# Four norms of a two-layer trunk: roots, transposes, a spread row and a branch sum are moved

## The chip, the cores and the metric

One core of a Trainium2 chip runs the whole kernel. The metric is the device time of one execution in microseconds (us); before the change it is 1823.37 us, the median of three runs (1820.4 to 1825.62). Engines are named as the profile names them: PE (TensorE, matrix multiply), PEld (its weight load), DVE (VectorE), ACT (ScalarE), POOL (GpSimd) and SP (the queue that issues the weight DMAs).

## The reference

```python
cond = silu(c)
for l in range(2):
    mod = cond @ w_ada[l] + b_ada[l]                 # six rows of 1024
    h = rms_norm(x, norm_mix_g[l]) * (1.0 + sc_m) + sh_m
    x = x + g_m * token_mixers(h, ...)               # four mixers A, B, C, D:
    #   merged = sum over b of sigmoid(h @ w_gate_b) * (mixer_b(h) @ w_branch[b]);  merged @ w_out
    h = rms_norm(x, norm_ffn_g[l]) * (1.0 + sc_f) + sh_f
    x = x + g_f * moe_ffn(h, ...)                    # router, shared expert, top 2 of 16 experts
```

x has 512 rows (tokens) of 1024 float32 features. `rms_norm` divides a row by the root of its mean square plus 1e-6.

## The kernel before, in words

The 512 tokens lie in four tiles of 128 partitions, t = 0 to 3, and x stays in SBUF as `x_res`. Every large product is made of three matmuls (`three`, L454 to L456): a float32 operand is split into a high part, rounded to fp32r, and a low part, the remainder. For a weight piece of 128x2048 the high part is an ACT copy (`high_until`, L926), the low part a POOL subtraction in four instructions of 512 columns (`low_until`, L1862). Two high and two low buffers alternate, so a piece's high waits for the last matmul of the piece two before it. Each engine runs one list of instructions in the order in which the program writes it and waits for the others by semaphores. No planner is used: the order is written by hand.

There are four norms, one ahead of the mixers and one ahead of the experts in each layer. They are written below as (layer, w), with w = 0 ahead of the mixers and w = 1 ahead of the experts. In each:

- `norm` on ACT squares tile t with a sum (L951). DVE makes the mean and adds epsilon (L1259), ACT takes the root (L955), DVE makes the reciprocal (L1262) and scales the tile into `merged` (L1263, `norm_tile`). ACT takes the root of tile t after the square of tile t + 2, as its list has it.
- `turn_h` on PE waits for all four scaled tiles. Then it transposes feature chunk by feature chunk (c = 0 to 7, four 128x128 transposes to a chunk, L472) into four PSUM banks `pj0` to `pj3` in turn.
- `norm_features` on DVE applies scale and shift to a chunk (L1271), ACT copies its high part (L963), and DVE subtracts for the low part (L1324). With w = 1 POOL makes the low part of the odd chunks (L1902). With w = 0 the chunk lies in one of three buffers, so that chunk c waits for the low part of chunk c - 3.
- With w = 0 the projection of mixer A follows. Its first half (weight piece "in A 0") needs the low parts of chunks 0 to 3, its second half ("in A 1") the rest. With w = 1 the router follows, on all eight chunks, and its result decides which rows go to which expert.

In `norm` the high of the next weight piece comes after the last root: "in A 0" with w = 0; with w = 1 that of "sh_up", the second piece of the shared expert ("sh_gate", the first, is made at the end of `output`).

Between the mixers and norm (l, 1) lie `branch` for D and `output`. In `branch` PE makes eight products (t, n) of 128x512 in two groups of four banks, DVE multiplies each with its gate (L1551), and for D as for B and C POOL adds the result into `merged` (L1891). `output` on PE waits for the last of these sums, transposes `merged` (L695), and multiplies with `w_out` in two halves of the output columns, n = 0 and 1. For each tile DVE multiplies by the mixer's gate row (L1576) and adds to x (L1580). After the second half PE spreads the row of the experts' gate over all partitions (`spread_row`, L738, into the banks `sc0` and `sc1`), and ACT copies it out (L942) after its last root.

Ahead of norm (0, 0) DVE and POOL weigh the first modulation weights. The four `norm_tile` calls stand between DVE's last-but-one and last reduction of them (L1289), whose sums PE needs (L491) before it may turn.

Of the kernel before, what the change touches and what calls it, by code (L numbers as in the profile page):

```python
# [24 lines left out]
ALU = mybir.AluOpType  # L25
# [6 lines left out]
P = 128  # L32
# [165 lines left out]
def trunk(nc, inp, out, known, stop=None, dbg=None):  # L198
# [21 lines left out]
    with ExitStack() as ctx:  # L220
# [37 lines left out]
        rstd = sb("rstd", [P, NT])  # L258
        st = sb("st", [P, 48])
# [21 lines left out]
        past = sb("past", [P, NT, N_EXP])  # L281
# [88 lines left out]
        def affine(w, c):  # L370

            return features[:, c, :] if w else logit[c % 3][:]

# [68 lines left out]
        def _(pe):  # L442
# [21 lines left out]
            def turn_h(l, w):  # L464

                for c in range(KC):
                    if c == 0:
                        for t in range(NT):
                            pe.wait_ge(*af("xn_ready", (l, w, t)))
                    dst = open_bank(f"pj{c % 4}", ("xnT", l, w, c))  # L470
                    for t in range(NT):
                        mm = nc.tensor.transpose(dst[:, t * P:(t + 1) * P], merged[:, t, c * P:(c + 1) * P], ident)  # L472
                    mm.then_inc(*ev(f"pj{c % 4}_full", ("xnT", l, w, c)))
# [215 lines left out]
            def output(l):  # L689
                for c in range(KC):  # L690
                    if c == 0:
                        pe.wait_ge(*af("merged_ready", (l, D, NT - 1, 1)))
# [4 lines left out]
                for n in range(2):  # L697
                    for k2 in range(2):
# [6 lines left out]
                        for t in range(NT):  # L705
# [7 lines left out]
                            elif t == NT - 1:  # L713
                                mm.then_inc(*ev("w_used", q))

# [150 lines left out]
            for l in range(DEPTH):  # L866
# [29 lines left out]
                spread_row(l, "out")  # L896
# [11 lines left out]
        def _(act):  # L908
# [36 lines left out]
            def norm(l, w):  # L945
                table(SQRT_SET)
                for i in range(NT + 2):
                    if i < NT:
                        if (l, w) != (0, 0):
                            act.wait_ge(*af("x_ready", (l, w, i)))  # L950
                        nc.scalar.activation(merged[:, i, :], x[:, i, :], ACT.Square, accum_out=ssq[:, i:i + 1]).then_inc(  # L951
                            *ev("square_sum", (l, w, i)))
                    if i > 1:
                        act.wait_ge(*af("mean_square", (l, w, i - 2)))
                        nc.scalar.activation(rstd[:, i - 2:i - 1], rstd[:, i - 2:i - 1], ACT.Sqrt).then_inc(  # L955
                            *ev("root", (l, w, i - 2)))
                if w:
                    spread_row(l, "out", g_bc)
                q = q_of["sh_gate", l, 0] if w else q_of["in", l, (A, 0, 512, 0)]
                high_until(q + w)  # L960
                for c in range(KC):
                    act.wait_ge(*af(f"pj{c % 4}_free", ("xnT", l, w, c)))
                    nc.scalar.activation(hT_hi[:, c, :], affine(w, c), ACT.Copy).then_inc(*ev("h_high", (l, w, c)))  # L963
# [149 lines left out]
            def output(l):  # L1113
# [8 lines left out]
                for k in range(4):  # L1122
                    high_until(q_of["out", l, (0, 0)] + k + 1)

# [94 lines left out]
            act.wait_ge(*af("small_loaded", 0))  # L1219
            for l in range(DEPTH):  # L1220
# [30 lines left out]
        def _(dve):  # L1251
# [5 lines left out]
            def norm_tile(l, w, t):  # L1257
                dve.wait_ge(*af("square_sum", (l, w, t)))
                nc.vector.tensor_scalar(rstd[:, t:t + 1], ssq[:, t:t + 1], 1.0 / D_MODEL, EPS, ALU.mult, ALU.add).then_inc(  # L1259
                    *ev("mean_square", (l, w, t)))  # L1260
# [5 lines left out]
            def norm_features(l, w):  # L1266
                for c in range(KC):
                    dve.wait_ge(*af(f"pj{c % 4}_full", ("xnT", l, w, c)))
                    if c >= 3 and w == 0:
                        dve.wait_ge(*h_low_done(l, w, c - 3))  # L1270
                    nc.vector.tensor_scalar(affine(w, c), bank[f"pj{c % 4}"][:], aff[:, 8 * w + c:8 * w + c + 1],  # L1271
                                            mod[:, l, 24 * w + c:24 * w + c + 1], ALU.mult, ALU.add).then_inc(
                        *ev(f"pj{c % 4}_free", ("xnT", l, w, c)))
# [814 lines left out]
```

## Time and profile before

| | |
|---|---|
| median of three runs | 1823.37 us |
| profiled execution | 1824.03 us, of which its span is 1822.2 us |
| PE busy | 1601.8 us, 88% of the span |
| DVE busy | 1051.0 us, 58% |
| POOL busy | 846.5 us, 46% |
| ACT busy | 741.3 us, 41% |
| mean granted PE clock | 0.951 of full speed |

In a row of a timeline the first number is the start in us from the beginning of the span, the second the time taken; then engine, source line, operation, what is written from what, the shape, and a count where several are merged. The bracket says how long the engine stood idle before it and what ended that.

### The profile page before, as it was taken

The numbers are of one execution on the slowest core, as the hardware profiler recorded it, in microseconds if no ns is written. First come the engines' busy times: TensorE is split into PE (matmuls) and PEld (weight loads), VectorE is DVE, ScalarE is ACT, GpSimd is POOL, SyncE is SP. The second block draws the span as 40 slices with busy tenths as digits, with TensorE's granted clock in tenths as the row PEclk, the third lists the DMA queues.
The fourth block names the chain that finished last, engine by engine and source line by source line (L and its number), as shares of the span: only waits on it lengthen the run. The fifth ranks groups of instructions, "written<-read, shape, count | busy, mean of one in ns | idle before, by whom it ended". The sixth has DMA issues, their size and how long they took to land.

```text
span 1822.2 us, 23336 instructions
## 1 busy us (share of the span) xinstructions
PE 1601.8 (88%) x8880; PEld 1349.4 (74%) x8880; DVE 1051.0 (58%) x1794; ACT 741.3 (41%) x1035; POOL 846.5 (46%) x599
## 2 busy tenths in 40 slices
PE   5799998899999989999649999978999998899992
PEld 5687786678777768888538878766877776888881
DVE  5426548646666464777551444755465465477774
ACT  1323245433332242767333334553342224267660
POOL 2354455455575534444244435425547354434441
PEclk9999999999999998999879999889999999999996
DMA  8244354245554237899453233222332322889994
GB/s 290 70 137 146 125 150 151 84 139 177 171 157 143 69 114 267 313 382 379 167 182 93 84 117 90 85 72 87 118 120 92 116 70 72 292 289 382 382 361 163
DMA packets 249212, 314.25 MB, mean 172 GB/s; under 512 B 8448, under 2 KB 196480, under 8 KB 249088
## 3 DMA queue, kind: packets, MB, share of 16 engines
q1 hardware_dynamic: 231568, 255.38, 42.7%
q10 hardware_dynamic: 12368, 38.35, 5.5%
q0 software_dynamic: 5152, 18.88, 2.9%
q8 instruction: 76, 1.25, 0.3%
q14 instruction: 48, 0.39, 0.1%
HBM read 268.54 MB, written 44.04 MB: 172 GB/s over the span
## 4 chain that ended last, share of the span: by engine, by line
PE 53%; DVE 22%; POOL 7%; DMA 7%; ACT 6%; issue 5%; ACTq 1%; SPq 1%; DVEq 0%; POOLq 0%
PE pj L454 13%; PE pj L456 13%; PE pj L455 13%; PE ov L625 4%; DVE hT_lo L1690 4%; ACT hT_hi L926 3%; POOL w_lo L1862 2%; DMA raw<-in_w_in 2%; PE tr L617 2%; DVE val L1761 2%; POOL merged L1891 2%; DVE hT_lo L1714 2%; PE sc L609 2%; ACT w_hi L926 1%; DVE w_lo L1690 1%
## 5 line engine op out<-in xcount | busy, mean ns | idle before, releaser
L454 PE MATMUL pj<-w_hi,hT_hi 128*128 128x256 f32 (+3 forms) x1744 | 615.7, 353 | 23.9 <-POOL w_lo L1858 11.9
L1862 POOL TENSOR_TENSOR w_lo<-raw,w_hi 128x512 fp32r<-128x512 f32 (+2 forms) x304 | 391.5, 1321 | 468.4 <-ACT w_hi L926 468.4
L456 PE MATMUL pj<-w_hi,hT_lo 128*128 128x256 f32 (+3 forms) x1744 | 594.5, 341 | 0.0
L455 PE MATMUL pj<-w_lo,hT_hi 128*128 128x256 f32 (+3 forms) x1744 | 594.4, 341 | 0.0
L454 PEld LDWEIGHTS pj<-w_hi,hT_hi 128*128 128x128 f32 x1744 | 335.5, 192 | 80.9 <-POOL w_lo L1858 16.2
L456 PEld LDWEIGHTS pj<-w_hi,hT_lo 128*128 128x128 f32 x1744 | 333.9, 191 | 36.9
L455 PEld LDWEIGHTS pj<-w_lo,hT_hi 128*128 128x128 f32 x1744 | 334.9, 192 | 32.0 <-issue 0.5
L926 ACT ACTIVATE w_hi<-raw 128x2048 fp32r<-128x2048 f32 (+2 forms) x94 | 178.3, 1897 | 200.7 <-PE pj L456 136.1
L1850 POOL TENSOR_TENSOR raw<-raw,cond 128x512 f32<-128x512 f32 x160 | 168.0, 1074 | 108.3 <-DMA raw<-in_w_ada 108.3
L1310 DVE TENSOR_REDUCE ada_part<-raw 128x128 f32<-128x1024 f32 x80 | 158.8, 1986 | 3.8 <-POOL raw L1850 3.8
L1069 ACT ACTIVATE logit<-logit,mneg 128x128 f32<-128x128 f32 (+1 forms) x96 | 54.0, 563 | 217.7 <-DVE mneg L1494 217.6
L625 PE MATMUL ov<-val,probT 128*128 128x64 f32 x640 | 97.8, 285 | 29.1 <-DVE probT L1511 21.0
L625 PEld LDWEIGHTS ov<-val,probT 128*128 128x128 f32 x640 | 86.9, 198 | 38.3 <-DVE probT L1511 27.5
L1858 POOL TENSOR_TENSOR w_lo<-gate,w_hi 128x2048 fp32r<-128x2048 f32 x11 | 52.6, 4783 | 76.4 <-ACT w_hi L926 76.4
L1525 DVE TENSOR_SCALAR qn<-ov,rinv 128x64 f32<-128x64 f32 x96 | 27.2, 284 | 96.0 <-PE ov L625 94.5
L1891 POOL TENSOR_TENSOR merged<-merged,gate 128x512 f32<-128x512 f32 x48 | 59.9, 1284 | 36.7 <-DVE gate L1551 36.7
L454 PE MATMUL pj<-w_hi,oT_hi 128*128 128x512 f32 x160 | 70.0, 438 | 2.5 <-DVE proj L1725 2.5
L455 PE MATMUL pj<-w_lo,oT_hi 128*128 128x512 f32 x160 | 67.7, 423 | 0.0
L456 PE MATMUL pj<-w_hi,oT_lo 128*128 128x512 f32 x160 | 67.5, 422 | 0.0
L1858 POOL TENSOR_TENSOR w_lo<-raw,w_hi 128x2048 fp32r<-128x2048 f32 x9 | 43.4, 4819 | 51.1 <-ACT w_hi L926 51.1
L454 PE MATMUL pj<-hT_hi,oT_hi 128*128 128x512 f32 x136 | 55.6, 409 | 11.0 <-DVEq L151 5.7
L617 PE MATMUL tr<-const,logit 128*128 128x128 f32 x320 | 61.6, 291 | 1.2 <-ACT logit L1076 1.2
(322 smaller groups left out, 2590.8 us busy)
## 6 DMA issues: line engine op xcount, KB each, us to landing
raw<-in_w_in SPq DMA_DIRECT2D x48, 1024.0 KB, 6.2
raw<-in_w_ada SPq DMA_DIRECT2D x80, 512.0 KB, 4.0
y_rows<-val ACTq DMA_DIRECT2D x34, 512.0 KB, 6.9
x_rows<-mask SPq DMA_DIRECT2D x23, 512.0 KB, 7.9
raw<-in_e_up SPq DMA_DIRECT2D x11, 1024.0 KB, 13.8
gate<-in_e_up SPq DMA_DIRECT2D x11, 1024.0 KB, 14.3
gate<-in_e_gate SPq DMA_DIRECT2D x10, 1024.0 KB, 13.7
merged<-in_e_down SPq DMA_DIRECT2D x10, 1024.0 KB, 12.3
```

Of the source, the lines that this page charges most:

```text
L454: nc.tensor.matmul(dst, sta[0], mov[0], start=first, stop=False)
L455: nc.tensor.matmul(dst, sta[0], mov[1], start=False, stop=False)
L456: return nc.tensor.matmul(dst, sta[1], mov[0], start=False, stop=final)
L617: mm = nc.tensor.transpose(dst[:, s * P:(s + 1) * P], logit[u % 3][:, s * P:(s + 1) * P], ident)
L625: mm = nc.tensor.matmul(dst[:, 0:HD], probT[:, s * P:(s + 1) * P], val[b % 2][:, s, h * HD:(h + 1) * HD], start=s == 0, stop=s == t)
L926: nc.scalar.activation(whi(p), raws(p), ACT.Copy).then_inc(*ev("w_high", p))
L1310: nc.vector.tensor_reduce(ada_part[:], rawp(q).rearrange("p (k n) -> p n k", k=KC), AX.X, ALU.add).then_inc(*ev("ada_summed", q))
L1690: nc.vector.tensor_tensor(wlo(q), raws(q), whi(q).bitcast(F32), ALU.subtract).then_inc(*ev("w_low_by_dve", q))
L1850: ins = nc.gpsimd.tensor_tensor(w[:, k:k + 4], w[:, k:k + 4], cond[:, k:k + 4].unsqueeze(2).to_broadcast([P, 4, P]), ALU.mult)
L1858: ins = nc.gpsimd.tensor_tensor(wlo(p), raws(p), whi(p).bitcast(F32), ALU.subtract)
L1862: ins = nc.gpsimd.tensor_tensor(wlo(p)[:, i:i + n], raws(p)[:, i:i + n], whi(p)[:, i:i + n].bitcast(F32), ALU.subtract)
L1891: nc.gpsimd.tensor_tensor(m, m, g, ALU.add).then_inc(*ev("merged_ready", (l, b, t, n)))
```

## The change

```diff
@@ turn_h on PE, all four norms
-                for c in range(KC):
-                    if c == 0:
-                        for t in range(NT):
-                            pe.wait_ge(*af("xn_ready", (l, w, t)))
-                    dst = open_bank(f"pj{c % 4}", ("xnT", l, w, c))
-                    for t in range(NT):
+                for t in range(NT):
+                    pe.wait_ge(*af("xn_ready", (l, w, t)))
+                    for c in range(KC):
+                        name = feature_bank(c)          # pj0 pj1 pj2 pj3 sc0 sc1 tr ov
+                        dst = bank[name] if t else open_bank(name, ("xnT", l, w, c))
                         mm = nc.tensor.transpose(dst[:, t * P:(t + 1) * P], merged[:, t, c * P:(c + 1) * P], ident)
-                    mm.then_inc(*ev(f"pj{c % 4}_full", ("xnT", l, w, c)))
+                        if t == NT - 1:
+                            mm.then_inc(*ev(name + "_full", ("xnT", l, w, c)))
@@ output on PE
-                        pe.wait_ge(*af("merged_ready", (l, D, NT - 1, 1)))
+                        pe.wait_ge(*af("mixed", (l, NT - 1, 1)))
...
+                    if n == 0:
+                        spread_row(l, "out")           # was called after output
@@ norm on ACT
-                for i in range(NT + 2):
...
-                if w:
-                    spread_row(l, "out", g_bc)
                 q = q_of["sh_gate", l, 0] if w else q_of["in", l, (A, 0, 512, 0)]
-                high_until(q + w)
+                for i in range(NT):
+                    if i == NT - 1:
+                        high_until(q)
+                    if (l, w) != (0, 0):
+                        act.wait_ge(*af("x_ready", (l, w, i)))
+                    step(nc.scalar.activation(merged[:, i, :], x[:, i, :], ACT.Square, accum_out=ssq[:, i:i + 1]),
+                         ("ssq", l, w, i))
+                    nc.scalar.activation(rstd[:, i:i + 1], ssq[:, i:i + 1], ACT.Sqrt, scale=1.0 / D_MODEL, bias=eps[:]).then_inc(
+                        *ev("root", (l, w, i)))
+                high_until(q + 1)
...
                 for c in range(KC):
-                    act.wait_ge(*af(f"pj{c % 4}_free", ("xnT", l, w, c)))
-                    nc.scalar.activation(hT_hi[:, c, :], affine(w, c), ACT.Copy).then_inc(*ev("h_high", (l, w, c)))
+                    if by_act(c):                       # odd c
+                        name = feature_bank(c)
+                        act.wait_ge(*af(name + "_full", ("xnT", l, w, c)))
+                        act.wait_ge(*af("factors", (l, w)))
+                        if c >= 3 and w == 0:
+                            act.wait_ge(*h_low_done(l, w, c - 3))
+                        nc.scalar.activation(affine(w, c), bank[name][:], ACT.Identity, scale=aff[:, 8 * w + c:8 * w + c + 1],
+                                             bias=mod[:, l, 24 * w + c:24 * w + c + 1]).then_inc(
+                            *ev(name + "_free", ("xnT", l, w, c)))
+                        high(c - 1)
+                        high(c)
@@ output on ACT
-                for k in range(4):
+                for k in range(3):
                     high_until(q_of["out", l, (0, 0)] + k + 1)
+                spread_row(l, "out", g_bc)
@@ norm_tile on DVE
-                dve.wait_ge(*af("square_sum", (l, w, t)))
-                nc.vector.tensor_scalar(rstd[:, t:t + 1], ssq[:, t:t + 1], 1.0 / D_MODEL, EPS, ALU.mult, ALU.add).then_inc(
-                    *ev("mean_square", (l, w, t)))
                 dve.wait_ge(*af("root", (l, w, t)))
@@ norm_features on DVE: the scale and shift only for even c, the rest as it was
@@ branch on DVE
+                        if b == D:
+                            m = merged[:, t, n * 512:(n + 1) * 512]
+                            if (t, n) == (0, 0):
+                                dve.wait_ge(*af("merged_ready", (l, C, NT - 1, 1)))
+                            dve.wait_ge(*af(name + "_free", ("br", l, b, t, n)))
+                            nc.vector.tensor_tensor(m, m, g, ALU.add).then_inc(*ev("mixed", (l, t, n)))
@@ POOL
-                    if b == A:
+                    if b in (A, D):
                         continue
```

Beside these, `eps` is a new column set by DVE at the start, which ACT waits for once, `past` moves into the first `logit` buffer, and the scale column (`factors`) has its own semaphore, which ACT waits for too.

## Rows read from the trace of the kernel before

**Rows 1.** The page, shares of the chain that ended last, by engine.
```profile
PE 53%; DVE 22%; POOL 7%; DMA 7%; ACT 6%; issue 5%; ACTq 1%; SPq 1%; DVEq 0%; POOLq 0%
```

**Rows 2.** Timeline of DVE, norm (0, 0): first tile's steps, then the last reduction.
```profile
42.34 0.15 DVE L1259 TENSOR_SCALAR rstd<-ssq 128x1 f32<-128x1 f32 x1
42.76 0.16 DVE L1262 RECIPROCAL rstd<-rstd 128x1 f32<-128x1 f32 x1 [0.27 <-ACT rstd L955]
...
47.48 3.71 DVE L1289 TENSOR_REDUCE gate<-qT 128x256 f32<-128x2048 f32 x1
```

**Rows 3.** Landing of the piece in A 0 of layer 0, issued at 27.36.
```profile
DMA to landing us min/median/max: 11.2/11.2/11.2
```

**Rows 4.** Timeline of PE, from norm (0, 0) into the projection.
```profile
52.69 6.53 PE L472 MATMUL pj<-const,merged 128*128 128x128 f32 x32 [0.43 <-DVE mod L1296]
60.15 0.47 PE L454 MATMUL pj<-w_hi,hT_hi 128*128 128x512 f32 x1 [0.93 <-DVE hT_lo L1324]
...
74.91 0.51 PE L454 MATMUL pj<-w_hi,hT_hi 128*128 128x512 f32 x1 [3.37 <-POOL w_lo L1862]
```

**Rows 5.** Timeline of DVE, first features of norm (0, 0).
```profile
53.89 1.59 DVE L1271 TENSOR_SCALAR logit<-pj,aff,mod 128x512 f32<-128x512 f32 x2 [0.45 <-PE pj L472]
55.40 0.69 DVE L1324 TENSOR_TENSOR hT_lo<-logit,hT_hi 128x512 fp32r<-128x512 f32 x1
```

**Rows 6.** Timeline of POOL; then stretch 75.0 to 78.8, third last number the granted clock.
```profile
69.89 10.00 POOL L1862 TENSOR_TENSOR w_lo<-raw,w_hi 128x512 fp32r<-128x512 f32 x8 [16.47 <-ACT w_hi L926]
...
75.00:78.80 3.80, 3.80 (x11) 2.93 (x12) 0.00 (x0) 0.00 (x0) 3.80 (x4) 0.58 0.73 238
```

**Rows 7.** DVE adding to x, and POOL's weight low at that time.
```profile
644.74 1.56 DVE L1580 TENSOR_TENSOR x_res<-x_res,gate 128x512 f32<-128x512 f32 x1
...
643.21 5.52 POOL L1862 TENSOR_TENSOR w_lo<-raw,w_hi 128x512 fp32r<-128x512 f32 x4 [5.86 <-ACT w_hi L926]
```

**Rows 8.** Other DVE lines by duration in ns: least, median, most.
```profile
L1556 DVE TENSOR_SCALAR aux<-const,mod x32: 277/280/1329, 586.9 to 1483.2; 128x128 f32<-128x128 f32 x32
...
L1316 DVE SCALAR_TENSOR_TENSOR aff<-mod,cols x4: 860/1108/4857, 52.6 to 1469.1; 128x8 f32<-128x8 f32 x4
```

**Rows 9.** Timeline of PE, the spread row after the output of layer 0.
```profile
652.14 1.95 PE L738 MATMUL sc<-aux,const 128*128 128x128 f32 x16
```

**Rows 10.** Timeline of ACT, weight high and first feature high of norm (0, 1).
```profile
659.26 1.91 ACT L926 ACTIVATE w_hi<-raw 128x2048 fp32r<-128x2048 f32 x1
661.61 0.63 ACT L963 ACTIVATE hT_hi<-gate 128x512 fp32r<-128x512 f32 x1 [0.44 <-DVE gate L1271]
```

**Rows 11.** Timeline of DVE, norm (0, 1): last output tile, last norm tile, features.
```profile
653.15 0.68 DVE L1576 TENSOR_TENSOR gate<-pj,proj 128x512 f32<-128x512 f32 x1
...
658.63 0.75 DVE L1263 TENSOR_SCALAR merged<-x_res,rstd 128x1024 f32<-128x1024 f32 x1
660.77 1.66 DVE L1271 TENSOR_SCALAR gate<-pj,aff,mod 128x512 f32<-128x512 f32 x2 [1.38 <-PE pj L472]
```

**Rows 12.** Timeline of POOL, last feature low of norm (0, 1).
```profile
669.44 1.28 POOL L1902 TENSOR_TENSOR hT_lo<-gate,hT_hi 128x512 fp32r<-128x512 f32 x1 [0.82 <-ACT hT_hi L963]
```

**Rows 13.** Norm (1, 0): ACT's last square; landing of in A 0, issued at 921.52.
```profile
927.64 1.06 ACT L951 ACTIVATE merged<-x_res 128x1024 f32<-128x1024 f32 x1 [3.53 <-DVE x_res L1774]
...
DMA to landing us min/median/max: 6.7/6.7/6.7
```

**Rows 14.** Timeline of PE, first matmul of the projection of layer 1.
```profile
941.17 0.48 PE L454 MATMUL pj<-w_hi,hT_hi 128*128 128x512 f32 x1 [1.66 <-DVE hT_lo L1324]
```

**Rows 15.** Branch D and output of layer 0: DVE, POOL's sums, then PE.
```profile
590.23 2.78 DVE L1551 SCALAR_TENSOR_TENSOR gate<-gate,pj 128x512 f32<-128x512 f32 x4 [0.61 <-PE pj L456]
595.82 2.78 DVE L1551 SCALAR_TENSOR_TENSOR gate<-gate,pj 128x512 f32<-128x512 f32 x4 [2.81 <-PE pj L456]
...
593.25 9.93 POOL L1891 TENSOR_TENSOR merged<-merged,gate 128x512 f32<-128x512 f32 x8
...
603.24 1.97 PE L695 MATMUL pj<-const,merged 128*128 128x128 f32 x16 [3.65 <-POOL merged L1891]
```

More of the change, by code:

```diff
@@ L258, in trunk @@
         rstd = sb("rstd", [P, NT])
+        eps = sb("eps", [P, 1])
         st = sb("st", [P, 48])
@@ L280, in trunk @@
         blk_i = sb("blk_i", [P, EXTRA + 1], I32)
-        past = sb("past", [P, NT, N_EXP])
+        past = logit[0][:, 0:NT * N_EXP].rearrange("p (t e) -> p t e", t=NT)
         rows_i = sb("rows_i", [P, 2, NT], I32)
@@ L372, in affine, with by_act, feature_bank @@
             return features[:, c, :] if w else logit[c % 3][:]
+        def by_act(c):
+            return c % 2 == 1
+        def feature_bank(c):
+            return ("pj0", "pj1", "pj2", "pj3", "sc0", "sc1", "tr", "ov")[c]
         def by_pool(w, c):
@@ L895, in _ @@
                     return
-                spread_row(l, "out")
                 turn_h(l, 1)
@@ L946, in norm @@
                 table(SQRT_SET)
-                for i in range(NT + 2):
[L948 to L956, printed above, removed]
@@ new lines, in norm, with high @@
+                high_until(q + 1)
+                def high(c):
+                    act.wait_ge(*af(feature_bank(c) + "_free", ("xnT", l, w, c)))
+                    nc.scalar.activation(hT_hi[:, c, :], affine(w, c), ACT.Copy).then_inc(*ev("h_high", (l, w, c)))
+                for c in range(KC):
+                    if by_act(c):
[9 more added lines that the diff above has]
+                        high(c)
@@ L1219, in _ @@
             act.wait_ge(*af("small_loaded", 0))
+            act.wait_ge(*af("zeros", 0))
             for l in range(DEPTH):
@@ L1267, in norm_features @@
                 for c in range(KC):
[L1268 to L1273, printed above, removed]
+                    if not by_act(c):
+                        name = feature_bank(c)
+                        dve.wait_ge(*af(name + "_full", ("xnT", l, w, c)))
+                        if c >= 3 and w == 0:
+                            dve.wait_ge(*h_low_done(l, w, c - 3))
+                        nc.vector.tensor_scalar(affine(w, c), bank[name][:], aff[:, 8 * w + c:8 * w + c + 1],
+                                                mod[:, l, 24 * w + c:24 * w + c + 1], ALU.mult, ALU.add).then_inc(
+                            *ev(name + "_free", ("xnT", l, w, c)))
                     if c >= 1:
@@ L1315, in factors @@
                 g = (COL_GMIX, COL_GFFN)[w]
-                step(nc.vector.scalar_tensor_tensor(
+                nc.vector.scalar_tensor_tensor(
                     out=aff[:, 8 * w:8 * w + 8], in0=mod[:, l, 24 * w + 8:24 * w + 16], scalar=1.0,
-                    in1=cols[:, l, g:g + 8], op0=ALU.add, op1=ALU.mult), ("aff", l, w))
+                    in1=cols[:, l, g:g + 8], op0=ALU.add, op1=ALU.mult).then_inc(*ev("factors", (l, w)))
+                dve.wait_ge(*af("factors", (l, w)))
             def h_low(l, w, c):
@@ L1777, in ffn @@
                         norm_tile(l + 1, 0, t - 2)
+            nc.vector.memset(eps[:], EPS)
             nc.vector.memset(mask[:], 0.0).then_inc(*ev("zeros", 0))
```

## The prediction

> **What bounds the kernel now.** I read the page first: the chain that ended last lies on PE for 53% and on DVE for 22% of the span [rows 1]. So a change pays where PE stands still. Then I read the timelines around the four norms and the two outputs, engine by engine, since a wait of PE there is ended by a different engine each time. At norm (0, 0) PE begins to turn at 52.69, once DVE's last reduction (47.48, 3.71 us) has given it the last sums, and begins the projection at 60.15; after the first half of it PE stands for 3.37 us until POOL's low of "in A 1" is there at 74.91 [rows 2, 4]. At norm (0, 1) the fourth scaled tile is ready at 658.63 + 0.75 = 659.4, the first chunk comes to DVE at 660.77, and the last low part is done at 669.44 + 1.28 = 670.7 [rows 11, 12]; that lets the router go, and all that follows hangs on the router. Norm (1, 0) lets the projection start at 941.17 [rows 14]. In branch D, PE waits 3.65 us for POOL's eight sums [rows 15]. (1, 1) repeats (0, 1), and the second branch D the first; I count them double.
>
> The sum is made against the profiled execution, 1824.03 us, of which 1822.2 is span. The median of three runs is 1823.37, so 0.7 lower; I add the sum of the differences to the median. What a measurement of this kernel can tell from no change is about 0.3%, 5.5 us.
>
> **The removed round trip.** A tile of `norm_tile` takes (47.48 - 42.34) / 4 = 1.29 us, of which 0.42 (42.34 to 42.76) are the mean and the wait for ACT's root [rows 2]. With the root made ahead on ACT a tile costs 0.87 us. Taken alone, this gives 4 x 0.42 = 1.7 us at norm (0, 0).
>
> **The price that decides: POOL's weight lows now lie under DVE's scaling.** A piece's low is four POOL instructions of 10.00 / 8 = 1.25 us [rows 6]. Before, the low of "in A 0" came after the norm tiles. Now ACT makes the high before the last square. A DVE subtraction of two 128x512 operands in SBUF takes 0.69 us alone [rows 5], and its add to x, of the same shape, 1.56 while POOL makes a low: asked for at 644.74, with POOL at work since 643.21 in steps of 1.26, it ends at 646.30, so it ran for 0.69 us from 645.6, where POOL's second instruction ended [rows 7]. So DVE waits for the end of the POOL instruction that is running, and I let them alternate. No row shows the scaling itself (L1263) beside POOL. The nearest is L1556, the same operation from SBUF to SBUF with 128 elements: median 280 ns, up to 1329 ns, so the wait strikes this operation too [rows 8]. Bounds: 0 at the one end; at the other DVE gets no turn until POOL's list is empty, as one L1316 shows with 4857 ns where its least is 860 [rows 8]. I take the wait for one POOL instruction, since L1580 and the worst L1556 lie there.
>
> The Trainium skill (SBUF — State Buffer, section "Who interferes with whom") says that `tensor_scalar` in the mode that uses both read ports competes with GpSimd for a shared pair of ports, and that whoever starts first blocks the other for the whole instruction. This rule speaks against the weight high ahead of the last square; by it each scaling would wait for at most one POOL instruction, which gives the 1826.0 us of the sum below; without such a wait it is the 1813.5 us of rival (a). No row of L1263 shows which.
>
> **Norm (0, 0).** "In A 0" lands at 27.36 + 11.2 = 38.6 [rows 3], its high (1.91, as in [rows 10]) is done at 40.5, and POOL has 10.0 us of lows to make with "in A 1", in steps from 40.5. The first scaling is asked for at 42.5 and runs from 43.05; then POOL and DVE alternate at 1.25 + 0.65 = 1.9 us, and the fourth ends at 49.4 instead of 47.5: +1.9. (Without the wait: 45.85, -1.6.) The last reduction and the sums follow as before, 52.69 - 47.48 = 5.2 us: PE turns from 54.6. Here all tiles are ready when PE gets there, so going tile by tile only delays: chunk 0 is full after 25 transposes and not after 4. 32 took 6.53 us (0.20 each, with bank waits), and 16 at full pace 1.97 (0.12) [rows 4, 15]; I take 0.18, so 4.5 us, and DVE starts at 59.2 instead of 53.89 [rows 5]. From there to the start of the projection it was 6.26 us for four chunks of 0.80 and 0.69 on DVE [rows 4, 5]. With half the scaling on ACT, a pair of chunks costs scale, high, low, 0.80 + 0.63 + 0.69 = 2.1 us instead of 2.6, and I get 5.6. Start of the projection: 64.8, against 60.15, +4.65. The second half began 14.76 us after the first, with 3.5 of standstill; "in A 1" is now ready, so it begins 11.25 after: 76.05 against 74.91, +1.1. After the standstill of before, PE ran for 3.8 us at a granted clock of 0.58 [rows 6], which cost 3.8 x 0.42 = 1.6 us. That falls away there, but PE now stands some 4.5 us ahead of the first half, and I charge half of 1.6 for it. Norm (0, 0): 1.1 - 1.6 + 0.8 = **+0.3 us**.
>
> **Branch D and the spread row.** POOL made eight sums in 9.93 us; the last three or so lay behind DVE's last product (595.82 + 2.78 = 598.6), and PE went on at 603.24 [rows 15]. DVE now does a product and a sum, 0.69 + 0.69 + 0.04 = 1.42 for each. In the first group a sum waits once for POOL's low (POOL is at it until 593.25); the four banks are given back at 590.9, 593.3, 594.6 and 596.0, so PE's second group is late, its first result comes at 597.6, and four times 1.42 later the last sum is there: 603.1 against 603.2, **-0.15 us** a layer. POOL's long additions are gone, but DVE is late in its place. The bounds are -3 (DVE keeps up with PE, whose last product is ready at 597.8, plus two steps) and +1.5 (two more waits for POOL).
> The row spread takes PE 1.95 us [rows 9]. Before, it lay where PE had nothing to do. Between the output halves PE has no gap, so it costs 1.85 us, and all of the second half is late by 1.85 - 0.15 = 1.7. ACT is spared 1.07 us of copies after the roots, which did not bind.
>
> **Norm (0, 1).** All times with that 1.7. The product of tile 3 is ready at 653.85 and not 652.15. Before, DVE took it only at 653.15, 1.0 us late, since it stood waiting for a root [rows 11]; now it takes it at once, and x is complete at 655.3. Tile 2 is ready at 652.65, its square and root are done at 654.05, then ACT makes the high of "sh_gate", 1.9 us, until 655.95 [rows 10]; so the last square is late by 0.65 and its root is done at 657.35. POOL starts the low at 656.0. The third tile is scaled until 658.2, the fourth waits for POOL until 659.45 and ends at 660.2 (before 659.4). Three tiles are turned by then, so the first chunk comes 0.3 later, at 660.5 instead of 660.77: before, this took 1.4 us. The rest is a chain of scale (DVE), high (ACT), low (DVE), 2.1 us for two chunks: the same as before, as DVE waits for ACT's high before it scales the next even chunk. The first low waits 0.7 for POOL's last weight low. The last feature low ends at 670.9 against 670.7: **+0.2 us**, and with (1, 1) +0.4. Cover: ACT's high of "sh_up" ends at 659.3, just before ACT has its first chunk; a later one would be felt in full.
>
> **Norm (1, 0).** Here x comes from gathers, and the piece "in A 0" is issued at 921.52 and lands at 928.2 [rows 13]. The last square was at 927.64. Now ACT waits for the landing, then makes the high until 930.1, and squares until 931.25; the root is done at 931.5. Behind the waiting high in ACT's list stand the square, the root and the high of "in A 1"; DVE's last scaling and PE's turning wait for the root. The scaling waits for POOL until 932.65 and is done at 933.4 (before 932.4). Chunk 0 is there at 933.75, and POOL now makes both lows, 10 us, under DVE's feature lows, each of which waits for up to one POOL instruction: chunk 3's low at 942.2, the projection at 942.3 against 941.17 [rows 14], +1.1. PE turned earlier and has stood for some 7 us by then, so I add half of the 1.6 from above: **+1.9 us**.
>
> **Sum.** 0.3 + 0.4 + 1.9 = 2.6 us. The time between the router and the end is taken to move with it: the row scatter waits for the router, and the expert weights of the last slots for the scatter. 1823.4 + 2.6 = **1826.0 us**: no change that can be told.
>
> **Rivals.** (a) *DVE's scaling does not wait for POOL.* For it: all 16 instances of before show 0.75, but none had POOL beside it. Norm (0, 0) is better by 3.55, so -3.2. At (0, 1) and (1, 1) the tile is ready at 658.3, the first chunk at 658.6, and with 9.7 us of features the end is 668.3, -2.4 each. At (1, 0) the projection starts 5.6 after 932.85, at 938.45, -2.7 + 0.8 = -1.9. Sum -9.9: 1813.5 us. (b) *The slow side: DVE gets no turn while POOL's list is full*, as in the 4857 ns of L1316. It decides once a scaling is asked for while a low of four instructions is running. At (0, 0) the four tiles are done at 50.6 + 3.5 = 54.1, 4.7 worse than forecast, +5.0; at (0, 1) and (1, 1) the fourth tile at 662.6, +1.9 each; at (1, 0) at 935.9, +4.4. Sum 13.2: 1836.6 us. Against it: DVE's adds got in after one instruction in all rows of that kind [rows 7]. (c) *Half the waits are hit*, since POOL and DVE don't meet in step: halfway between (a) and the forecast, -3.7, 1819.7 us.
>
> **How the numbers follow.** Forecast 0.50, (a) 0.25, (b) 0.13, (c) 0.12. Faster by over 0.3% (under 1817.9): (a) and a little of (c), 0.28. Slower (over 1828.9): (b) and the cases of the forecast where both clock penalties come in full and the landing is later, 0.20. Within: 0.52. The range of 1813 to 1832 holds (a), (c), the forecast and not (b). The forecast's own range is 1821 to 1830.
>
> **What would show it.** In the profile after: L1263 with a median well over 0.75 us (up to 2.0) if the wait is there, 0.75 if (a) holds, over 4 if (b). The first projection matmul of layer 0 near 64.8 and no standstill of PE 11 us later. The spread row on PE at about 630.7, and the second half 1.85 us later against the first. The last sum of branch D at about 603. In norm (1, 0) ACT's last square after 930. The forecast is wrong if the scaling stays at 0.75, or if chunk 0 of norm (0, 0) is full much sooner than 4.5 us after the first transpose.

## The result and the profile after

The changed kernel takes 1835.8 us (median of 16 runs, 1829.2 to 1840.2), the kernel before 1823.6 in the same comparison (16 runs, 1813.5 to 1829.5). The ratio is 1.0064, 95% interval [1.0049, 1.0079]: slower by about 12 us, more than the 0.3% that this kernel's measurement can tell. The forecast was 1826.0, no change, and its range ended at 1832. The profiled execution of the changed kernel took 1836.35 us, of which 1834.5 is span.

The page of the changed kernel, shares of the chain that ended last (before: [rows 1]):
```profile
PE 53%; DVE 21%; DMA 8%; POOL 6%; ACT 6%; issue 5%; ACTq 1%; SPq 1%; DVEq 0%; POOLq 0%
```
The shares hardly move, so this view says little. The time has to be looked for place by place. Both traces have 8880 matmuls; matched one by one, they show how much later the changed kernel is at each place:

| stretch | changed minus before, us | forecast |
|---|---|---|
| norm (0, 0) and its projection | +1.7 | +0.3 |
| mixers, layer 0 and 1 | +4.5, -3.9 | 0 |
| branch D and output transposes, each layer | +0.2, -0.3 | -0.15 each |
| output, norm (0, 1), router, ranks | +1.0 | +0.2 |
| the same for (1, 1) | +3.3 | +0.2 |
| norm (1, 0) and its projection | +2.7 | +1.9 |
| experts, layer 0 and 1 | -0.2, +1.7 | 0 |
| from the last expert matmul to the end | +1.7 | 0 |

The sum is 12.3, the difference of the spans, up to rounding. The two rows of the routers need care. At the transposes of the router's result the changed kernel has lost 2.9 us since the start of the output in layer 0 and 2.9 in layer 1. In layer 0 some 2 of them vanish after that, because the kernel before ran the stretch behind (683 to 691) at a granted clock of 0.57 in its one profile; b2_dadd (below), which changes nothing there, gets 3.1 back at the same place. The mixers carry no change of their own, and two profiles of one and the same kernel differ there by 3.5 us (below, b1_again), so single profiles are read at the places alone and whole times by the ratios.

**Norm (0, 0).** Timeline of DVE in the changed kernel (start, duration):
```profile
42.60 1.00 DVE L1283 TENSOR_SCALAR merged<-x_res,rstd 128x1024 f32<-128x1024 f32 x1
43.70 1.57 DVE L1283 TENSOR_SCALAR merged<-x_res,rstd 128x1024 f32<-128x1024 f32 x1
...
48.54 3.72 DVE L1311 TENSOR_REDUCE gate<-qT 128x256 f32<-128x2048 f32 x1
```
The wait is there: three of four scalings take 1.57 us, and over all norms the line's least, median and most are
```profile
L1283 DVE TENSOR_SCALAR merged<-x_res,rstd x16: 753/1259/1581, 42.6 to 1535.2; 128x1024 f32<-128x1024 f32 x16
```
The last reduction starts 1.06 later than in [rows 2] (forecast 1.9: the tiles follow each other every 1.68 us and not every 1.9, and the first scaling waited for 0.25 only; POOL's eight steps took 11.67 us and not 10.0, so POOL waits as well). PE, same kernel, then its granted clock (stretch, length and PE busy, clock, DMA share, GB/s):
```profile
53.75 1.09 PE L480 MATMUL pj<-const,merged 128*128 128x128 f32 x4 [0.43 <-DVE mod L1318]
65.16 0.77 PE L463 MATMUL pj<-w_hi,hT_hi 128*128 128x512 f32 x1 [5.10 <-DVE hT_lo L1347]
```
```profile
65.10:69.00 3.90, 3.84 (x9) 0.50 0.00 0
69.00:80.00 11.00, 11.00 (x48) 0.98 0.01 1
```
The first chunk reaches DVE at 59.41 (forecast 59.2), the projection starts at 65.16 (64.8), and PE no longer stands before the second half. But after 5.10 us of standing the engine is at its lower level, 1.2 GHz, for 3.9 us.

**The router.** PE, ACT and POOL at norm (0, 1) of the changed kernel:
```profile
666.32 0.66 PE L480 MATMUL pj<-const,merged 128*128 128x128 f32 x4 [0.59 <-DVE merged L1283]
673.94 0.58 PE L463 MATMUL ov<-hT_hi,rw_hi 128*16 128x512 f32 x1 [6.53 <-ACT gate L980]
681.70 0.42 PE L738 MATMUL tr<-const,logit 16*128 16x16 f32 x4 [0.68 <-ACT logit L1148]
```
```profile
673.09 0.76 ACT L980 ACTIVATE gate<-ov,mod,aff 128x512 f32<-128x512 f32 x1
```
```profile
675.37 1.27 POOL L1932 TENSOR_TENSOR hT_lo<-gate,hT_hi 128x512 fp32r<-128x512 f32 x1 [0.84 <-ACT hT_hi L971]
```
This is what the forecast had missed. The router adds up in bank `ov`, and `feature_bank(7)` is `ov` too. Before, the features used the four `pj` banks only, and the router's first matmul was issued at 664.94, under the features. Now it waits until ACT has taken chunk 7 out of the bank, the last of all chunks but for its high and low. PE stands 6.53 us, starts at the lower level, and the whole router comes behind the features. Before, the router's result was transposed 1.6 us after the end of the last feature low (670.72; [rows 12]). The router's first matmul and that transpose, kernel before:
```profile
664.94 0.48 PE L454 MATMUL ov<-hT_hi,rw_hi 128*16 128x512 f32 x1
...
672.31 0.42 PE L727 MATMUL tr<-const,logit 16*128 16x16 f32 x4 [0.68 <-ACT logit L1126]
```
Now it is 681.70 - 676.64 = 5.1 us after the last low.

**Norm (1, 0)**, ACT, DVE and PE of the changed kernel:
```profile
935.92 1.91 ACT L936 ACTIVATE w_hi<-raw 128x2048 fp32r<-128x2048 f32 x1 [4.24 <-DMA raw<-in_w_in]
937.73 1.04 ACT L963 ACTIVATE merged<-x_res 128x1024 f32<-128x1024 f32 x1
...
939.23 0.17 DVE L1282 RECIPROCAL rstd<-rstd 128x1 f32<-128x1 f32 x1 [3.96 <-ACT rstd L965]
...
948.97 0.77 PE L463 MATMUL pj<-w_hi,hT_hi 128*128 128x512 f32 x1 [6.00 <-issue]
```
The last square waits for a weight that has not landed: ACT's high stands in its list ahead of the square. x was complete at 933.5.

### The profile page after: what moved, and what is told of

It is laid out like the page before. It is cut to its first block, busy times and chain, and to the rows that moved or that the text cites. A ratio compares the mean times of both kernels' runs of the same rounds, so it can differ in the third digit from the quotient of the medians.

```text
span 1834.5 us, 23331 instructions
## 1 busy us (share of the span) xinstructions
PE 1607.4 (88%) x8880; PEld 1348.8 (74%) x8880; DVE 1045.2 (57%) x1779; ACT 751.5 (41%) x1051; POOL 832.7 (45%) x583
## 3 DMA queue, kind: packets, MB, share of 16 engines
q1 hardware_dynamic: 231568, 255.38, 42.3%
q8 instruction: 76, 1.25, 0.3%
## 4 chain that ended last, share of the span: by engine, by line
PE 53%; DVE 21%; DMA 8%; POOL 6%; ACT 6%; issue 5%; ACTq 1%; SPq 1%; DVEq 0%; POOLq 0%
PE pj L463 13%; PE pj L464 13%; PE pj L465 13%; PE ov L634 4%; DVE hT_lo L1719 4%; DMA raw<-in_w_in 3%; ACT hT_hi L936 3%; POOL w_lo L1892 2%; DVE val L1790 2%; ACT w_hi L936 2%; DVE hT_lo L1743 2%; PE tr L626 2%; PE sc L618 1%; DVE w_lo L1719 1%; DVE ada_part L1332 1%
## 5 line engine op out<-in xcount | busy, mean ns | idle before, releaser
L463 PE MATMUL pj<-w_hi,hT_hi 128*128 128x256 f32 (+3 forms) x1744 | 617.1, 354 | 29.4 <-POOL w_lo L1888 12.3
L1892 POOL TENSOR_TENSOR w_lo<-raw,w_hi 128x512 fp32r<-128x512 f32 (+2 forms) x304 | 396.2, 1335 | 514.2 <-ACT w_hi L936 514.1
L1534 DVE COPY probT<-tr 128x128 f32<-128x128 f32 (+3 forms) x128 | 61.8, 483 | 1.8 <-PE tr L626 1.3
```

Of the source, the lines that this page charges most:

```text
L463: nc.tensor.matmul(dst, sta[0], mov[0], start=first, stop=False)
L1534: nc.vector.tensor_copy(probT[:, 0:w], bank["tr"][:, 0:w]).then_inc(*ev("tr_free", (l, b, j)))
L1892: ins = nc.gpsimd.tensor_tensor(wlo(p)[:, i:i + n], raws(p)[:, i:i + n], whi(p)[:, i:i + n].bitcast(F32), ALU.subtract)
```

## The experiments

The kernels form three groups: e1 to e4; b1_roots, b2_dadd, b3_spread and z1_best; c1 to c3 and b1_again. Each group ran on one chip, beside 33 runs of the kernel before on the same chip, and each ratio is to these. The first four are the changed kernel with one part undone or mended.

**e1: the router's bank.** The changed kernel, and at w = 1 the chunk that frees its bank first gets `ov`:
```diff
+            if w:
+                return ("ov", "pj1", "pj2", "pj3", "sc0", "sc1", "tr", "pj0")[c]
             return ("pj0", "pj1", "pj2", "pj3", "sc0", "sc1", "tr", "ov")[c]
```


> The changed kernel, with the bank of chunk 7 in the norms ahead of the experts now pj0 and that of chunk 0 the bank ov. Theory 1 (single sites add up): the router writes to ov, which in the changed kernel is free only when ACT has scaled chunk 7, so all of its 24 matmuls (5.6 us at full clock) come after the features instead of under them. With ov given back after chunk 0 the router ends about 0.9 us after the last feature low, not 4.4: 3.5 us less in each layer, 7 us in all against the changed kernel. Rival (the loss is VectorE waiting for GpSimd, in the scaling and in the sums of branch D): no change, within 1 us.

1828.75 us, ratio to before 1.0033 [1.0018, 1.0048]. PE in e1, norm (0, 1):
```profile
664.01 0.40 PE L465 MATMUL ov<-hT_hi,rw_hi 128*16 128x512 f32 x1 [1.90 <-DVE hT_lo L1349]
...
672.95 0.41 PE L740 MATMUL tr<-const,logit 16*128 16x16 f32 x4 [0.68 <-ACT logit L1150]
```
From the start of the second output half to this transpose it is 42.3 us before, 43.5 in the changed kernel and 40.0 in e1, and within 0.1 us the same in layer 1. So the bank costs 3.5 us a layer at this place, and 5.7 us of the whole time by the ratios (0.0031), where 7 had been expected.

**e2: the weight highs back behind the norm**, as before the change:
```diff
-                    if i == NT - 1:
-                        high_until(q)
...
-                high_until(q + 1)
+                high_until(q + w)
```
(and four output highs instead of three.) 

> The changed kernel, with the weight highs back where they were: in A 0 after the last square and root, in A 1 after the features, sh_gate at the end of the output. Theory 1: in norm (1, 0) the last square starts when x is complete (933.6 and not 937.7 in the trace of the changed kernel) and the scaling waits no more, some 4.5 us less; at (0, 1) and (1, 1) the fourth tile is ready 2.1 us sooner each; at (0, 0) about nothing (the standstill before the second half comes back, the scaling still lies under a low): -8 to -9 us in all against the changed kernel. Rival (VectorE's waits for GpSimd are the whole loss): -11 us or more, and nothing else needed. A third, that the standstill at (0, 0) costs more than the early highs: +2 us.

1831.65 us, 1.0035 [1.0013, 1.0057]: about 5 us less than the full change, where 8 to 9 had been expected. At (1, 0) this kernel is 4.7 us better than the changed one. Its scalings there take 0.75 again, and none of its squares waits for a landing. At (0, 1) and (1, 1) the last feature low ends 1.9 us sooner than in the changed kernel, but the router's result comes only 0.7 sooner, since bank `ov` still holds it back; that is where the rest of the expected gain stays out. So the highs ahead of the square are a loss of their own, most of it at (1, 0).

**e3: the row spread behind the turning, on top of e1.** The row goes to `pj0` and `pj1`, whose chunks are early in the list:
```diff
-                    if n == 0:
-                        spread_row(l, "out")
...
                 turn_h(l, 1)
+                spread_row(l, "out")
                 router(l)
```


> As e1_banks, with the row spread taken out from between the output halves and put behind the turning of norm (l, 1), in the banks pj0 and pj1, its copies on ScalarE behind the features (w = 1 banks: ov, pj0, pj1, pj2, sc0, sc1, tr, pj3). Theory 1: PE's second output half starts 1.85 us sooner in each layer and PE has time for the row behind the turning, so -3.7 us against e1_banks, -10.7 against the changed kernel. Rival (the row only fills a gap that would open anyway): same as e1_banks.

1826.24 us, 1.0016 [0.9999, 1.0034], 0.0017 below e1. The intervals overlap, but the matched traces show the step: e1's second half starts 1.7 us late against its first in both layers (1.8 from its second matmul on), e3's 0.0, and the router follows no later.

**e4: norm (0, 0) turned chunk by chunk**, the rest of the changed kernel as it is:
```diff
+                if (l, w) == (0, 0):
+                    for c in range(KC):
+                        ...
+                        for t in range(NT):
+                            mm = nc.tensor.transpose(dst[...], merged[:, t, ...], ident)
```


> The changed kernel, with norm (0, 0) turned chunk by chunk again, the other three norms tile by tile. Theory 1: chunk 0 is full after 4 transposes (about 1.2 us) and not after 5.7, so the projection starts 4.4 us sooner and its second half too; with PE's shorter standstill part of the slow-clock start of 1.7 us may go as well: -4 to -6 us. Rival (the turning at (0, 0) is hidden behind the wait for weights of the second half): 0.

1832.38 us, 1.0046 [1.0028, 1.0063]. PE of e4, and its clock after that:
```profile
54.37 3.65 PE L483 MATMUL pj<-const,merged 128*128 128x128 f32 x16 [0.43 <-DVE mod L1329]
61.93 0.47 PE L463 MATMUL pj<-w_hi,hT_hi 128*128 128x512 f32 x1 [0.92 <-issue]
```
```profile
62.00:66.00 4.00, 4.00 (x18) 1.00 0.00 0
```
PE turns until it can project, stands 0.92 instead of 5.10 us, and starts at 2.4 GHz. By the end of the projection it is 5.2 us ahead of the changed kernel, 3.2 of them in the start. By the ratios it is 3.3 us (0.0018), with intervals that overlap.

**b1_roots: the kernel before, with only the root made by ScalarE alone.**
```diff
-                        act.wait_ge(*af("mean_square", (l, w, i - 2)))
-                        nc.scalar.activation(rstd[...], rstd[...], ACT.Sqrt)...
+                    nc.scalar.activation(rstd[:, i:i + 1], ssq[:, i:i + 1], ACT.Sqrt, scale=1.0 / D_MODEL, bias=eps[:])...
```


> The kernel before, with only the root moved: square, then root with scale and epsilon on ScalarE, no mean on VectorE; features, turning, highs and rows as before. Theory 1: a norm tile costs VectorE 0.87 us and not 1.29, and no tile waits for the square two tiles on: -1.6 at (0, 0), though the high of in A 0 comes earlier and puts the scaling under GpSimd's low (+1 to +3.5), -2.5 at the other three norms each: -6 to -8 us against the kernel before. Rival (the root's round trip was hidden): within 1 us.

1814.17 us, 0.9946 [0.9926, 0.9967]: the best kernel of all. DVE at (0, 0), and PE at (1, 0):
```profile
43.65 1.57 DVE L1259 TENSOR_SCALAR merged<-x_res,rstd 128x1024 f32<-128x1024 f32 x1
...
47.01 0.75 DVE L1259 TENSOR_SCALAR merged<-x_res,rstd 128x1024 f32<-128x1024 f32 x1
```
```profile
927.05 4.77 PE L473 MATMUL pj<-const,merged 128*128 128x128 f32 x24 [26.51 <-DVE merged L1259]
...
936.23 0.47 PE L455 MATMUL pj<-w_hi,hT_hi 128*128 128x512 f32 x1 [1.66 <-DVE hT_lo L1320]
```
At (0, 0) it gains nothing, as the scalings now lie under POOL's lows by themselves: ACT is free sooner and makes the weight highs sooner. Its gain is at (0, 1), 3.6 us from the second output half to the transposes of the router's result, at (1, 0), 3.0, and at (1, 1), 3.6: more than the 6 to 8 us expected of the whole.

**b2_dadd: the kernel before, with branch D added up by DVE.**
```diff
+                            nc.vector.tensor_tensor(m, m, g, ALU.add).then_inc(*ev("mixed", (l, t, n)))
```


> The kernel before, with only branch D's sums moved to VectorE. Theory 1: the last sum comes 0.15 to 0.3 us sooner in each layer, nothing else moves: 0 (-0.6). Rival (VectorE's sums hold back the banks and PE's second group, and that is part of the loss): +2 us or more.

1825.81 us, 1.0014 [0.9997, 1.0031]: no difference that can be told. PE of b2_dadd, the start of the output transposes, which waits 1.67 against 3.65 in [rows 15], because PE itself is late:
```profile
604.62 1.97 PE L695 MATMUL pj<-const,merged 128*128 128x128 f32 x16 [1.67 <-DVE merged L1558]
```

**b3_spread: the kernel before, with the row spread between the halves.** 

> The kernel before, with only the row spread moved between the output halves on PE (ScalarE's copies stay after the roots). Theory 1: PE has no gap there, each second half is 1.85 us late and the gap after it was free: +3.7 us. Rival (the time is won back after the output, since the root or the gate row comes sooner): 0.

1827.70 us, 1.0029 [1.0010, 1.0048]. The second halves are late by 1.7 to 1.8, and the transposes of the router's result by the same 1.8 in both layers: nothing of it was won back up to there.

**z1_best: the changed kernel with e1 to e4 together**; at (0, 0) "in A 1" keeps its early high, and both highs wait there for the last scaling. 

> A version put together from the sites: root on ScalarE; (0, 0) turned chunk by chunk, with the highs of in A 0 and in A 1 after the fourth scaled tile; the other norms turned tile by tile; highs of in A 0 of layer 1 after the last root, of sh_gate in the output as before; router's bank free after chunk 0; row spread behind the turning; half the scaling on ScalarE, branch D's sums on VectorE. Theory 1: against the kernel before -6 at (0, 0), -4 each at (0, 1) and (1, 1), -2 at (1, 0): -14 to -17 us, ratio 0.991. Rival (a gain at one site is given back in the weight-bound expert stage): -5 us.

1817.71 us, 0.9960 [0.9945, 0.9975]. The four single steps of e1 to e4 are 0.0031, 0.0029, 0.0017 and 0.0018, 0.0095 in all; together they gave 0.0104. So the parts add up, within intervals of about 0.002 each. But 0.991 had been expected, with the roots' gain on top of the mended parts. It is not better than b1_roots, so what is left of the change beside the roots (eight banks, tile-wise turning, half the scaling on ScalarE, branch D) gives nothing or costs a little in sum; place by place it does both, as the next kernels show.

**c1_chunks, c2_chunks_best, c3_chunks_best_dpool, b1_again.** c1 is e1 with every norm turned chunk by chunk, by e4's branch opened to all four:
```diff
-                if (l, w) == (0, 0):
+                if True:
```
c2 is the same line in z1_best, and c3 is c2 with branch D added up by POOL. 

> Edit: the changed kernel with the bank order of e1 (the router's bank is the first chunk's at w = 1), and every norm turned chunk by chunk again, as before the change; all else stays (weight highs ahead of the last square, spread row between the halves, D added up by VectorE). Theory: tile-wise turning finishes early and lets TensorE stand before the first projection, which then starts at the lower clock level: in the traces at (1, 0) the first 12 or so projection matmuls of z1_best are 0.43 us apart and those of b1_roots 0.235, and e4 showed 3 to 5 us at (0, 0). So against e1 (ratio 1.0033) about 5 us at (0, 0) and 2 at (1, 0) come back, 7 in all: ratio 0.9995, and the first projection matmuls of layer 1 at full clock. Rival: the gap before the projection is set by VectorE's feature lows, and only the late first chunk of (0, 0) counts: 3 us, ratio 1.0016, with the projection of layer 1 still starting at the lower level.

> Edit: z1_best with every norm turned chunk by chunk, not (0, 0) alone. Theory (tile-wise turning costs the clock at (1, 0) and gives nothing at the others): 2.1 us less than z1_best there (0.9960), at (0, 1) and (1, 1) within 0.5 us each: ratio 0.9948, and the first projection matmuls of layer 1 0.235 us apart. Rival: at (0, 1) and (1, 1), where the fourth tile is the last to come and TensorE is asked for chunk 0 at once, the 28 transposes done ahead are worth some 0.5 to 1 us each, so that the gain of (1, 0) is used up: 0.9960.

> Edit: as c2_chunks_best, and branch D added up by POOL as before the change. What is left of the change is the root on ScalarE, half of the scaling on ScalarE, and the router's bank. Theory: b2_dadd put the sums on VectorE at 1.0014 [0.9997, 1.0031], and in single traces POOL's sums gain or lose under 0.5 us a layer, so no difference to c2_chunks_best that can be told: 0.9948, at most 0.001 lower. Rival: the long POOL additions let TensorE stand less in the mixer than VectorE's products and sums do, 1 to 1.5 us a layer: 0.9935. Against b1_again it tells what half the scaling on ScalarE is worth: by the traces of (0, 1) and (1, 1) up to 1 us each, so 0.001 lower than b1; if it is not lower, the halves are worth nothing.

> Edit: none against b1_roots (before, with ScalarE alone making the root); run on the same chip as the three others, since they are compared with it. Theory (the removed round trip is worth 9 to 10 us): 0.9946 within 0.002. If it were above 0.998, the gain of b1_roots lay in its chip and not in the kernel.

c1: 1833.15 us, 1.0047 [1.0021, 1.0073]. c2: 1821.43 us, 0.9986 [0.9968, 1.0004]. c3: 1820.47 us, 0.9972 [0.9955, 0.9989]. b1_again: 1817.27 us, 0.9951 [0.9931, 0.9972].

b1_again came as expected, and with b1_roots it settles that the roots are worth about 9 us. c3 is, as expected, not told apart from c2. For the turning, both theory and rival gave better times than c1 and c2 have.

At (0, 1) and (1, 1) the fourth tile is the one that PE waits for. Its scaling and the first feature on DVE, then the last feature low on POOL, in e1 (turned tile by tile) and in c1 (chunk by chunk):
```profile
659.38 1.58 DVE L1285 TENSOR_SCALAR merged<-x_res,rstd 128x1024 f32<-128x1024 f32 x1
661.38 0.81 DVE L1295 TENSOR_SCALAR gate<-ov,aff,mod 128x512 f32<-128x512 f32 x1 [0.42 <-PE ov L482]
...
670.08 1.27 POOL L1934 TENSOR_TENSOR hT_lo<-gate,hT_hi 128x512 fp32r<-128x512 f32 x1 [0.82 <-ACT hT_hi L973]
```
```profile
662.37 1.57 DVE L1297 TENSOR_SCALAR merged<-x_res,rstd 128x1024 f32<-128x1024 f32 x1
665.33 0.81 DVE L1307 TENSOR_SCALAR gate<-ov,aff,mod 128x512 f32<-128x512 f32 x1 [1.38 <-PE ov L485]
...
674.41 1.28 POOL L1946 TENSOR_TENSOR hT_lo<-gate,hT_hi 128x512 fp32r<-128x512 f32 x1 [0.82 <-ACT hT_hi L985]
```
From the start of the fourth scaling to the end of the last low it is 12.0 us in e1 and 13.3 in c1. From the second output half to the transposes of the router's result it is 40.0 against 41.4 in both layers, and 38.0 in z1_best against 39.7 and 40.5 in c2. So here the turning by tiles is a gain of 1.4 to 2.5 us a norm: three tiles are turned while the fourth is made. Theory had put it at up to 0.5, the rival at up to 1.

At (0, 0), where all four tiles are ready when PE comes to them, c1 is 3.7 us ahead of e1 by the end of the projection, so there the turning by tiles is a loss, as e4 showed. At (1, 0) there is no difference (+3.4 and +3.5 against before). What they have in common there is in PE's first projection row of layer 1. c3, c1 and c2 in turn, and the clock in the 6 us around it in c3, then c1:
```profile
936.07 0.47 PE L465 MATMUL pj<-w_hi,hT_hi 128*128 128x512 f32 x1 [3.48 <-issue]
```
```profile
934.00:940.00 6.00, 3.93 (x17) 1.00 0.55 178
```
```profile
946.73 0.76 PE L465 MATMUL pj<-w_hi,hT_hi 128*128 128x512 f32 x1 [3.83 <-issue]
```
```profile
946.00:952.00 6.00, 5.27 (x13) 0.50 0.49 170
```
```profile
932.80 0.47 PE L465 MATMUL pj<-w_hi,hT_hi 128*128 128x512 f32 x1 [4.09 <-issue]
```
With eight banks PE has nothing left to turn once all chunks are in, whatever their order, and it stands 3.5 to 4.1 us; turned tile by tile it stands 7.23 us in z1_best. c3 came through at 2.4 GHz, c1 did not, and c2 fell to the lower level five matmuls later. In b1_roots, with four banks, each chunk's transposes wait for a free bank, PE has work until shortly before the projection (1.66 us of standing) and keeps its level. But four banks do not keep it by themselves. b2_dadd and b3_spread have this norm as it was before the change, stand 1.67 and 1.66 us, and their clock fell after three matmuls. PE of b2_dadd, with the clock after it:
```profile
941.20 0.48 PE L454 MATMUL pj<-w_hi,hT_hi 128*128 128x512 f32 x1 [1.67 <-DVE hT_lo L1324]
```
```profile
941.20:945.20 4.00, 4.00 (x11) 0.60 0.68 236
```
While it turned ahead of that (932.0 to 939.5) its granted clock was 0.56, and 0.75 in the kernel before, which kept 2.4 GHz. So the eight banks lengthen the standstill. That they cost the level at (1, 0) is likely where PE stood 6.00 and 7.23 us, and not shown for c1 and c2. A kernel with four banks and all else of c3 was not tried. ScalarE's halves give next to nothing there: from the first scaled chunk to the start of the projection it is 936.23 - 928.18 = 8.05 us in b1_roots and 936.07 - 928.08 = 7.99 in c3. By these places c1 should be about 1 us ahead of e1 (-3.7 at (0, 0), +1.4 at each norm ahead of the experts, 0 at (1, 0)); its ratio is 0.0014 above, with intervals that overlap. Its one profile is 5.9 and 3.4 us longer than e1's in the two mixers, which have no change.

## Why the prediction was wrong

**The root's round trip.** I priced it at 0.42 us a tile at (0, 0), 1.7 us, and elsewhere only against the chains around it. b1_roots shows that (0, 0) gives nothing and the other three norms 3.0 to 3.6 each: about 9 us, and the sum held no such gain as a term of its own. The next step hid it: the weight highs.

**POOL's lows under DVE's scaling: right as a mechanism.** A scaling of 0.75 us takes up to 1.58. The Trainium skill (SBUF — State Buffer, section "Who interferes with whom") says that the one that starts first blocks the other for its whole instruction; the trace agrees: no scaling waited for more than one POOL instruction of 1.25 us. Rival (b), DVE starved, is out by the same row, though its time of 1836.6 is nearest to the measured one. I put 12.5 us between waits (+2.6) and no waits (-9.9, rival (a)), and e2 got about 5 back by moving the highs. At (0, 0) it could get none of the 3.55 that I counted there: the waits also struck e2 and b1_roots at that norm, where no high was moved ahead of the last square.

**Norm (0, 0): +0.3, measured +1.7.** The start of the first chunk and of the projection were met within 0.4 us, the first by luck: PE turned from 53.75 and not from 54.6, and DVE had the first chunk 5.7 us later and not 4.6, since 24 transposes ran 0.21 us apart and not 0.18. The mis-sized term is the clock: I charged half of 1.6 for the new standstill. The first matmuls of the projection ran for 3.9 us at 0.50, a loss of 1.95, and the second half began 13.2 us after the first, where I had 11.25.

**Branch D: -0.15 a layer**, measured +0.2 and -0.3. DVE's product and sum took 1.33 us together (1.42 in the sum), and PE's second group was late by 2.2, waiting for banks as worked out. The step held.

**Spread row: +1.85 a layer**, measured +1.7 to +1.8.

**Norms (0, 1) and (1, 1): the step that failed.** It reads "The last feature low ends at 670.9 against 670.7: +0.2 us", with "that lets the router go, and all that follows hangs on the router". The first half held: counted from the start of the second output half, the last low ends 2.2 us earlier than before, where I had 1.5. The second did not. I read in the trace what ended the router's last wait before the change (POOL's low, [rows 12]) and took it for its release after it, without asking which bank the router opens, though `feature_bank` names `ov` in the diff. That is 3.5 us a layer by e1, and with it the router's result is 2.9 us later than before in each layer, where the sum had 0.2. With the 5.7 us of e1 the sum would have been 2.6 + 5.7 = 8.3, 1831.7 us.

**Norm (1, 0): +1.9, measured +2.7.** The wait for the landing is as forecast, its mechanism and its order. The weight landed 7.0 us after its issue instead of 6.7, and again the clock came in full: 2.1 us, where I had 0.8.

**From the last expert to the end: 0, measured +1.7.** Nothing in my text names it. The last store of an expert lands as soon as before, and still POOL's first gather is later. ACT's issue and POOL's gather, changed kernel and b1_roots:
```profile
1805.49 0.33 ACTq L1224 DMA_DIRECT2D y_rows<-val  x1
1810.71 0.98 POOL L1964 DMA_INDIRECT gate<-y_rows,rows_i  x1 [23.50 <-ACTq L154]
```
```profile
1783.27 0.33 ACTq L1200 DMA_DIRECT2D y_rows<-val  x1
1786.96 0.98 POOL L1931 DMA_INDIRECT gate<-y_rows,rows_i  x1 [21.86 <-ACTq L154]
```
From issue to gather it is 5.2 us in the changed kernel, the e and c kernels and z1_best, and 3.7 to 4.1 in the kernel before and the b kernels; the landing is 3.1 and 2.9 us after the issue in the two shown. So some 1.5 us of z1's and c3's distance to b1_roots lie here.

In sum, by the table, 12.3 against 2.6: the first norm of each layer, with the clock in full, makes 2.2 of the 9.7 us between them, the two stretches of the router 3.9, the tail 1.7. The other 2 are in branch D, the mixers and the experts, where single profiles wander by more than that. The 3.9 of the routers are too low by some 2, for the reason given under the table.

## What to carry to other kernels

Before pricing a wait that moves, list for each resource that the diff hands out anew (here eight banks for four) who opens it next, and from what event; the last releaser seen in the old trace says nothing on it. Do the transposes tile by tile where the last tile is what TensorE waits for (1.4 to 2.5 us gained a norm here), and chunk by chunk where all tiles are ready when it comes (3.7 to 5.2 us lost here). And do the parts of a bundled change alone: one part here was worth 9 us by itself, and so the others together, by the difference to the 12 us of the whole, cost some 21.

## What the runs showed beyond that

- **TensorE's level after a standstill.** Ahead of the first projection it went on at 2.4 GHz after standing 0.92 (e4), 1.66 (b1_roots) and 3.48 us (c3 at (1, 0)), and was at 1.2 GHz after 3.83 (c1 at (1, 0)), 5.10 and 6.00 us (the changed kernel at both norms), for 4 to 5.5 us of matmuls; at (1, 0) this cost 1.6 (c2) to 2.4 us (c1). But the length of the standstill does not decide it alone: b2_dadd fell after 1.67 us at (1, 0), and the kernel before after 3.37 us ahead of the second half at (0, 0) [rows 4, 6].
- **A fetch of instructions in front of the last gather.** In the changed kernel one packet of the queue q14, kind instruction, starts between the landing and the gather; in b1_roots there is none in the last microsecond before the gather. The same holds for all the others: with 5.2 us from issue to gather one starts 1.3 to 1.6 us after the landing, and with 3.7 to 4.1 none starts later than 0.1 us after it. DMA queues in 1808.6 to 1810.7 of the changed kernel (packets, MB, share):
```profile
q14 instruction: 1, 0.01, 1.2%
```
That this fetch delays the gather, and that the place of the code in the program decides it, is argued from these rows and was not tried.
- **One profile wanders.** b1_again is b1_roots over again, and its profile is 8.3 us longer: 3.5 and 3.4 of that lie in the two mixers with branch D. At the norms (0, 1), (1, 0) and (1, 1) the two agree within 0.4 us ((1, 0): -3.0 and -2.6 against before). A difference of whole profiles of this size is no effect of an edit.
